# Rotary halves exchanged by VectorE, squares of two norms folded, and the convolution's norm one chunk later

## What was changed

The permutation on TensorE and ScalarE's copies of q and k go. VectorE reads the projected bank directly: it multiplies the upper half's partitions into the lower half's and the reverse (two operations on 64 partitions each, the sign now in the sine table), multiplies by the cosine, and frees the bank. This is done at chunks 4 to 7 instead of 7 to 10. VectorE adds the two halves of the convolution norm's squares, so that two blocks instead of four are summed on TensorE. It also adds the first three quarters of the pre-attention norm's squares, so that four blocks instead of eight are summed, all after chunk 29. The taps are spread to chunk 18 instead of 16, and the steps of the convolution's norm stand one chunk later.

```diff
@@ -87,7 +87,7 @@
 TAP_ORDER = [(w, k) for pair in ((0, 1), (2, 3)) for w in range(TAPS) for k in pair]
-TAP_STEPS = [4] * 2 + [12] * 3 + [8] * 4 + [8] * 6
+TAP_STEPS = [4] * 2 + [7] * 4 + [8] * 11
@@ -414,11 +413,6 @@
                     else:
                         project(c, A, H_O, 4, CB, first=2 * (c == CH_XO))
-                    if CH_K <= c < CH_K + 4:
-
-                        i = c - CH_K
-                        pe.wait_ge(s["qk_raw"], l * 4 + i + 1)
-                        mm(M[i][:], swap, qk[:, i * 512:(i + 1) * 512], start=True, stop=True).then_inc(s["swapped"], 1)
                     if c == 12:
@@ -446,19 +440,27 @@
                         m.then_inc(s["r_norm_sum"], 1)
                     if c == 18:
-                        pe.wait_ge(s["conv_tap"], (l + 1) * (TAPS * CB))
-                        column_sum(M[0][:, 0:S], cz, CB).then_inc(s["ln_mean"], 1)
-
                         pe.wait_ge(s["r_inverse"], l + 1)
                         for h in range(HEADS):
                             m = mm(M[2 + h // 2][:, (h % 2) * S:(h % 2 + 1) * S], ident[:, 32 * h:32 * h + 1].broadcast_to([P, P]),
                                    r_rms, start=True, stop=True)
                         m.then_inc(s["r_factor"], 1)
                     if c == 19:
-                        pe.wait_ge(s["ln_squares"], l + 1)
-                        column_sum(M[1][:, 0:S], tmp, CB).then_inc(s["ln_var"], 1)
-                    if CH_MIX < c <= CH_MIX + 3:
-                        norm_sum(M[2][:, 0:S], l * 3 + 1, (c - CH_MIX - 1,) if c < CH_MIX + 3 else (2, 3))
+
+                        pe.wait_ge(s["conv_tap"], (l + 1) * (TAPS * CB))
+                        column_sum(M[0][:, 0:S], cz, CB).then_inc(s["ln_mean"], 1)
+                    if c == 20:
+                        pe.wait_ge(s["ln_folded"], l + 1)
+                        column_sum(M[1][:, 0:S], tmp, 2).then_inc(s["ln_var"], 1)
+                    if c == CH_MIX + 3:
+
+                        pe.wait_ge(s["mix_squares_added"], l * 2 + 2)
+                        for k in (0, 1):
+                            mm(M[2][:, 0:S], ones, tmp[:, k * S:(k + 1) * S], start=k == 0, stop=False)
+                        pe.wait_ge(s["squares"], (l * 3 + 1) * 4 + 4)
+                        for k in (6, 7):
+                            m = mm(M[2][:, 0:S], ones, tmp[:, k * S:(k + 1) * S], start=False, stop=k == 7)
+                        m.then_inc(s["norm_sum"], 1)
                     if c == CH_XQ + 1:
@@ -730,7 +732,8 @@
             load_table(ACT.Sin)
             act.wait_ge(s["angle"], 1)
-            activate(sin[:], gates[:, 256:512], ACT.Sin)
+            activate(sin[0:P // 2], gates[0:P // 2, 256:512], ACT.Sin, scale=-1.0)
+            activate(sin[P // 2:P], gates[P // 2:P, 256:512], ACT.Sin)
             activate(cos[:], gates[:, 512:768], ACT.Sin).then_inc(s["sin_done"], 1)
             pairs_done = counter(act)
             for l in range(depth):
@@ -760,13 +763,6 @@
                         i = u - 1
                         round_piece(l, H_MEMN + i, b_hi[:, i * 1024:(i + 1) * 1024], qk[:, i * 1024:(i + 1) * 1024])
-                    if CH_Q <= u < CH_V:
-                        i = u - CH_Q
-                        if i == 0:
-                            act.wait_ge(s["part_split"], l * PIECES + H_MEMN + 2)
-                        copy(qk[:, i * 512:(i + 1) * 512], src[:]).then_inc(s["qk_raw"], 1)
-                        act.wait_ge(s["qk_raw"], l * 4 + i + 1)
-                        act.sem_inc(free, 1)
                     if CH_V <= u < CH_SG:
                         i = u - CH_V
@@ -808,6 +804,10 @@
                         load_table(ACT.Exp)
                     if u == CH_XO:
                         load_table(ACT.Sqrt)
+                    if u == 20:
+                        act.wait_ge(s["ln_var"], l + 1)
+                        root(rstd[:], M[1][:, 0:S], 2.0).then_inc(s["ln_root"], 1)
+                        load_table(ACT.Silu)
                     if u < CH_XO:
                         round_chunk(c, steps_done)
                     if u == 15:
@@ -821,15 +821,11 @@
                         load_table(ACT.Sqrt)
                         act.wait_ge(s["r_norm_sum"], l + 1)
                         root(r_rms, M[2][:, 0:S], 2.0).then_inc(s["r_root"], 1)
-                    if u == 18:
+                    if u == 19:
                         act.wait_ge(s["ln_centred"], l + 1)
                         activate(tmp[:, 0:1024], cz[:], ACT.Square, scale=(2 * CB * P) ** -0.5).then_inc(s["ln_squares"], 1)
-                    if u == 19:
                         load_table(ACT.Sqrt)
-                        act.wait_ge(s["ln_var"], l + 1)
-                        root(rstd[:], M[1][:, 0:S], 2.0).then_inc(s["ln_root"], 1)
-                        load_table(ACT.Silu)
                         round_piece(l, H_R, a_hi[:, 0:1024], r[:])
                     if u == 20:
                         act.wait_ge(s["ln_scaled"], l + 1)
@@ -1030,6 +1026,13 @@
                     ve.tensor_tensor(tmp[:, 0:512], tmp[:, 0:512], tmp[:, i * 512:(i + 1) * 512], ALU.add).then_inc(s["squares_added"], 1)
                     dve.wait_ge(s["squares_added"], l * 2 + i)
+                def add_mix_squares(i):
+
+                    dve.wait_ge(s["squares"], (l * 3 + 1) * 4 + i + 1)
+                    ve.tensor_tensor(tmp[:, 0:512], tmp[:, 0:512], tmp[:, i * 512:(i + 1) * 512], ALU.add
+                                     ).then_inc(s["mix_squares_added"], 1)
+                    dve.wait_ge(s["mix_squares_added"], l * 2 + i)
+
                 def scale_quarter(i):
                     for k in (2 * i, 2 * i + 1):
@@ -1068,16 +1071,19 @@
                         m.then_inc(s["z_made"], 1)
                         dve.wait_ge(s["z_made"], l * 2 + i + 1)
                         dve.sem_inc(bank_free[JOB[u] % RB], 1)
-                    if 7 <= u <= 10:
-                        i = u - 7
-                        dve.wait_ge(s["sin_done"], 1)
-                        dve.wait_ge(s["swapped"], l * 4 + i + 1)
+                    if CH_Q <= u < CH_V:
+
+                        i = u - CH_Q
+                        if i == 0:
+                            dve.wait_ge(s["sin_done"], 1)
+                        raw_heads = job(JOB[u])[:].rearrange("p (h t) -> p h t", h=2)
                         x = qk[:, i * 512:(i + 1) * 512].rearrange("p (h t) -> p h t", h=2)
                         y = tmp[:, i * 512:(i + 1) * 512].rearrange("p (h t) -> p h t", h=2)
-                        two = [P, 2, S]
-                        ve.tensor_tensor(y, M[i][:].rearrange("p (h t) -> p h t", h=2), sin[:].unsqueeze(1).broadcast_to(two),
-                                         ALU.mult)
-                        link(ve.tensor_tensor(x, x, cos[:].unsqueeze(1).broadcast_to(two), ALU.mult))
+                        for mine, other in ((slice(0, P // 2), slice(P // 2, P)), (slice(P // 2, P), slice(0, P // 2))):
+                            ve.tensor_tensor(y[mine], raw_heads[other], sin[mine].unsqueeze(1).broadcast_to([P // 2, 2, S]), ALU.mult)
+                        ve.tensor_tensor(x, raw_heads, cos[:].unsqueeze(1).broadcast_to([P, 2, S]), ALU.mult
+                                         ).then_inc(bank_free[JOB[u] % RB], 1)
+                        freed(dve, l, JOB[u])
                         ve.tensor_tensor(x, x, y, ALU.add).then_inc(s["rotated"], 1)
                     if u == 13:
                         dve.wait_ge(s["decay_in"], 16)
@@ -1092,12 +1098,6 @@
                         ve.reciprocal(r_rms, r_rms).then_inc(s["r_inverse"], 1)
                     if u == 18:
-                        dve.wait_ge(s["ln_mean"], l + 1)
-                        for k in range(CB):
-                            blk = cz[:, k * S:(k + 1) * S]
-                            m = ve.scalar_tensor_tensor(out=blk, in0=M[0][:, 0:S], scalar=-1.0 / (CB * P), in1=blk,
-                                                        op0=ALU.mult, op1=ALU.add)
-                        m.then_inc(s["ln_centred"], 1)
                         dve.wait_ge(s["r_factor"], l + 1)
                         for h in range(HEADS):
                             head = r[:, h * S:(h + 1) * S]
@@ -1107,6 +1107,14 @@
                         for i in range(2):
                             freed(dve, l, JOB[CH_SG] + i)
                         ve.tensor_tensor(r[:], r[:], sg[:], ALU.mult).then_inc(s["plain_ready"], 1)
+                    if u == 19:
+
+                        dve.wait_ge(s["ln_mean"], l + 1)
+                        for k in range(CB):
+                            blk = cz[:, k * S:(k + 1) * S]
+                            m = ve.scalar_tensor_tensor(out=blk, in0=M[0][:, 0:S], scalar=-1.0 / (CB * P), in1=blk,
+                                                        op0=ALU.mult, op1=ALU.add)
+                        m.then_inc(s["ln_centred"], 1)
                     if u == 20:
```

(22 more changed lines are left out.)

## The computation

```python
h = _rmsnorm(x, norm_mix_g[l]); u = h @ w_in[l]
q = _rotary(u[..., :o_q]...); k = _rotary(u[..., o_q:o_k]...); v = u[..., o_k:o_v]...
r = _retention(q, k, v)
r = r * lax.rsqrt(jnp.mean(r * r, axis=-1, keepdims=True) + EPS)
r = silu(u[..., o_v:o_g]) * (r * ret_norm_g[l])
y_conv = _conv_module(u[..., o_g:o_c], ...)   # a * sigmoid(g), 31 taps per channel, LayerNorm, silu, projection
x = x + (g_ret * (r @ w_ret_out[l]) + g_conv * y_conv) @ w_mix_out[l]
x = x + _cross_attention(_rmsnorm(x, norm_xattn_g[l]), _rmsnorm(mem, norm_mem_g[l]), ...)
x = x + _grouped_moe(_rmsnorm(x, norm_ffn_g[l]), ...)

# _rotary, with t1 and t2 the halves of a head's 128 features
return concatenate([t1 * cos - t2 * sin, t2 * cos + t1 * sin])
```

## Baseline

| | |
|---|---|
| median of 3 runs | 1123.11 us (1122.66 to 1124.71) |
| profiled execution | 1122.95 us, span 1121.0 us |
| PE busy | 1071.0 us, 96% of the span |
| DVE busy | 964.1 us, 86% |
| ACT busy | 765.3 us, 68% |
| 56 to 140 us of the span | PE 84.0 us busy, DVE 83.9, ACT 40.5 |
| TensorE's granted clock there | 1.00 |

### Its profile

How to read it: one execution, slowest core, us unless ns; L and a number is a source line. 1 busy time by engine, 2 the same in 40 slices (tenths; PEclk the granted TensorE clock), 3 DMA queues, 4 the chain that set the end, 5 groups by cost and what they waited for, 6 DMA issues and landing times.

```text
span 1121.0 us, 17903 instructions
## 1 busy us (share of the span) xinstructions
PE 1071.0 (96%) x6706; PEld 957.0 (85%) x6708; DVE 964.1 (86%) x1093; ACT 765.3 (68%) x843; POOL 0.2 (0%) x4
## 2 busy tenths in 40 slices
PE   5999999999999999999999999999989999999997
PEld 5999999988887787878789999998878878778786
DVE  6999977565799999999958998766658999999997
ACT  5634563554798888989744444645558898988884
POOL 0000000000000000000000000000000000000000
PEclk9999999999899999999999999999989999999999
DMA  9644445442599999999825453544319999999991
GB/s 381 245 152 165 160 133 184 153 145 76 213 388 371 382 372 391 398 387 372 361 75 189 153 176 124 170 172 153 109 41 350 397 396 379 376 381 379 384 398 43
DMA packets 40385, 287.88 MB, mean 257 GB/s; under 512 B 4480, under 2 KB 4736, under 8 KB 5632
## 3 DMA queue, kind: packets, MB, share of 16 engines
q1 hardware_dynamic: 40320, 287.00, 67.3%
HBM read 285.93 MB, written 1.05 MB: 256 GB/s over the span
## 4 chain that ended last, share of the span: by engine, by line
PE 76%; ACT 14%; DVE 5%; issue 3%; DMA 1%; ACTq 0%; SPq 0%; DVEq 0%
PE bank L375 11%; PE bank L377 10%; PE bank L376 10%; PE bank L620 9%; PE bank L621 8%; ACT whi L678 8%; PE bank L599 5%; PE bank L550 3%; PE bank L542 3%; PE bank L633 3%; PE bank L634 3%; ACT gates L678 2%; ACT L690 1%; PE bank L392 1%; PE bank L391 1%
## 5 line engine op out<-in xcount | busy, mean ns | idle before, releaser
L955 DVE TENSOR_TENSOR wlo<-raw,whi 128x2048 fp32r<-128x2048 f32 x268 | 603.6, 2286 | 66.7 <-ACT whi L678 65.2
L678 ACT ACTIVATE whi<-raw 128x2048 fp32r<-128x2048 f32 x268 | 508.5, 1914 | 75.0 <-PE bank L377 37.3
L375 PE MATMUL bank<-a_hi,whi 128*128 128x256 f32 x960 | 277.2, 289 | 5.6 <-DVE a_lo L955 5.4
L376 PE MATMUL bank<-a_lo,whi 128*128 128x256 f32 x960 | 272.2, 284 | 0.0
L377 PE MATMUL bank<-a_hi,wlo 128*128 128x256 f32 x960 | 272.2, 284 | 0.0
L375 PEld LDWEIGHTS bank<-a_hi,whi 128*128 128x128 f32 x960 | 184.2, 192 | 9.6 <-issue 4.5
L376 PEld LDWEIGHTS bank<-a_lo,whi 128*128 128x128 f32 x960 | 184.4, 192 | 1.2 <-issue 1.0
L377 PEld LDWEIGHTS bank<-a_hi,wlo 128*128 128x128 f32 x960 | 184.3, 192 | 0.0
L633 PE MATMUL bank<-whi,b_lo 128*128 128x512 f32 x256 | 109.8, 429 | 0.1
L634 PE MATMUL bank<-wlo,b_lo 128*128 128x512 f32 x256 | 100.6, 393 | 0.0
L1166 DVE SCALAR_TENSOR_TENSOR cz<-zp,vec,cz 128x256 f32<-128x256 f32 x240 | 97.7, 478 | 0.0
(11 more groups left out here) (212 smaller groups left out, 1642.1 us busy)
## 6 DMA issues: line engine op xcount, KB each, us to landing
raw<-experts_in SPq DMA_DIRECT2D x192, 1024.0 KB, 7.0
raw<-dense_in SPq DMA_DIRECT2D x76, 1024.0 KB, 5.0
qk<-mem_in SPq DMA_DIRECT2D x2, 1024.0 KB, 10.0
xT<-x_in SPq DMA_DIRECT2D x1, 1024.0 KB, 5.0
out<-tmp SPq DMA_DIRECT2D x4, 256.0 KB, 2.5
const<-constants_in SPq DMA_DIRECT2D x1, 730.5 KB, 6.3
const<-constants_in SPq DMA_DIRECT2D x1, 512.0 KB, 17.3
vec<-vectors_in SPq DMA_DIRECT2D x1, 282.0 KB, 6.6
```

The lines of the kernel that those rows point to most:

```text
L375: mm(out, hi[:, w], src[0][:, x], start=k == 0, stop=False)
L376: mm(out, hi[:, w], src[1][:, x], start=False, stop=False)
L678: return activate(out, src, ACT.Copy)
L955: return ve.tensor_tensor(out, src, hi.bitcast(F32), ALU.subtract)
```

## Forecast, written ahead of the run

TensorE was taken to set the pace in the dense chunks: 6.0 us shed less 2.5 us of waiting for the last tap, 3.5 us per layer, 7 us in two, so 1,116.0 us, range 1,111.5 to 1,120.0.

## Measured

Run time stayed within half a per cent, down by 0.23%.

The changed kernel takes 1120.86 us (median of 17 runs, 1119.26 to 1122.03) against 1123.28 us for the kernel before (17 runs on the same chip). The ratio is 0.9977, with a 95% interval of 0.9970 to 0.9984: about 2.4 us gained, a third of the 7 us forecast and outside the range. The profiled execution took 1120.86 us, its span is 1118.7 us.

What follows compares the result with a forecast made beforehand.

Steps and rivals of the forecast that it cites:

- 6.0 us of work shed: TensorE, per layer: exchanges 3.44 us, half the LayerNorm's squares sum 0.86, half the sum before the attention norm 1.73.
- The four exchanges: Permutations on TensorE in the rotary chunks: four of 0.86 us each removed, 3.44 us per layer.
- The price of VectorE's rotary: VectorE's rotary chunks: four operations instead of three, half the partitions costing as much as all, 2.5 us more in four chunks.
- The forecast's way to a slower kernel: VectorE: partition-crossing operations out of PSUM cost twice as much, 5.5 us more backlog per layer, 1,127 us; slower given 0.06.
- The wait for the last tap: TensorE, before the sum that follows the convolution's taps: waits some 2.5 us per layer for VectorE's last tap.
- an idle time of VectorE of 1.58 us: VectorE, in the work ahead of the last tap: about 1.1 us of its 1.58 us wait comes back.
- a later norm (0.4 us): Norm before the attention: one more addition ahead of its root, 0.4 us, about offset by the wait before the retention output.
- the wait ahead of the retention output: Before the retention output: this wait gives back about the 0.4 us that the later norm's addition costs.
- the expert stage moves forward with the dense stage: Expert stage: bound by transfers that start when dense chunks release their buffers, so it moves forward with the dense gain.

## Looking back

### Why the prediction was wrong

The main cause of the small gain: the taps of the convolution, multiply-adds on VectorE, end too late. VectorE comes to its last eight taps only behind the scaling of r and one remainder, and TensorE stands still for 3.2 us per layer ahead of the sum of the convolution norm's mean. Moving those eight taps ahead of the other work on VectorE, with no work added or taken away, brought the kernel from 1120.86 us to 1112.40 us. In the traces the stage around it is 3.9 us shorter in the first layer and 3.2 us in the second; a lead of 1.5 us was there before that stage began, behind a different clock at 18 to 21 us of the span.

The forecast had this wait in its sum, at 2.5 us per layer, and nothing else of weight: 6.0 us of work shed less 2.5. The step that failed is that cost. It was 3.2 us of wait per layer, 1.6 us of low clock behind it in the first layer, and some 0.6 us per layer of other waits that the forecast had set against each other.

Point by point:

- **That TensorE sheds some 6 us of work per layer was nearly right, at 5.7.** The four exchanges gave 3.12 us by chunk 16 (the retention norm's sum at 126.22 us instead of 129.34), against 3.44 forecast. The sum of the convolution norm's squares went from 1.73 to 0.88 us. Undoing the folded norm alone made the second layer's stage 1.07 us longer, with a norm that was 0.65 us shorter, so its sums were worth 1.72 us.
- **The price of VectorE's rotary was too low.** The forecast took an operation on half the partitions to cost as much as one on all, 0.6 us more per rotary chunk and 2.5 per layer. That held for the duration: 688 ns for 64 partitions by 512 columns, 686 for 128. But operations that read one half of the partitions and write the other did not overlap with their neighbours: each started when the one ahead of it had ended, 0.70 us after it started, where the first two of the old operations came 0.60 us apart. A rotary chunk got 0.91 us dearer, so 3.6 us per layer. Whether the crossing or the half width does this, no run tells apart. The forecast's way to a slower kernel, a doubled price, did not come about. The Trainium skill, "Vector Engine (DVE) Microarchitecture Reference", section 3.8 on the reshape front-end, says that an instruction of 33 to 64 partitions can write either half of the partitions. The trace agrees, as these operations do so.
- **The wait for the last tap was seen, but mis-sized:** 2.5 us forecast, 3.2 measured in each layer. The dearer rotary put 1.1 us more than forecast on VectorE's backlog. Two terms went the other way: an idle time of VectorE of 1.58 us went entirely, where 1.1 were forecast, and TensorE came 0.3 us later than forecast. The 0.4 us that are left were not traced.
- **What the wait does to TensorE's clock was missed.** In the first layer the granted clock went from 1.00 to 0.50, from 2.4 to 1.2 GHz, after 3.2 us of idle time; the sum of 1.73 us took 3.17, and the matmuls behind it 0.21 us each instead of 0.12. Needless products in the wait kept the clock at 1.00, and the way from the mean's sum to the squares' sum took 8.62 us instead of 10.25: 1.6 us. In the second layer the clock stayed up after the same wait. The Trainium skill, "TensorE: Matmul & The Clock Gate", Part 1, "What's actually happening", has the low clock as the resting state that activity lifts; the first layer's records agree, 0.50 right behind the idle time and 1.00 again within 5 us.
- **Waits behind it were netted too kindly.** The forecast set a later norm (0.4 us) against the wait ahead of the retention output that would go (0.76 us in each layer, and it did go). The norm got 0.65 us longer, as its additions and its last sums now follow one another after the last chunk: 3.37 us from the last addition to x to the root, 2.72 with the old sums. And TensorE now waits 0.73 and 0.72 us ahead of the convolution's projection (chunk 23), since the convolution's norm ends later. This too hangs on the late tap: with the taps moved ahead the wait was gone.

The sum for both layers from these numbers: 11.4 us of work less, minus 6.4 (two waits for the tap), 1.6 (clock), 1.3 (later norm), 1.45 (ahead of chunk 23), plus 1.5 (wait gone ahead of the retention output), gives 2.2 us; measured 2.4. In the first layer all of it cancelled: the pre-attention norm's root starts at 216.56 us, before at 216.58. The exchange by VectorE alone, with the norms left as they were, gave 1119.59 us against 1123.74 beside it, a gain whose interval overlaps that of the whole change. That the expert stage moves forward with the dense stage held: 1.6 us of lead at the second layer's norm were 2.3 us at the end of the span.

### What to carry to other kernels

When work goes from a full engine to one that is nearly full, find the next point where the first waits for the second, and look there at the second engine's program order: eight taps behind 5 us of work that could come later cost more than the whole change gained. Price the moved work by the time from one start to the next, taken from rows of the same kind, and not by the duration of an operation: the rotary was 0.91 us dearer per chunk, not 0.6. A wait of TensorE can have a price beyond its length where the granted clock falls behind it: here 1.6 us on top of 3.2, in one layer of two. Adding squares early on another engine saves TensorE work, but what is summed only after the last chunk lengthens the norm's own chain (0.65 us here).

### What was not expected of the hardware

The same wait of 3.2 us lowered TensorE's clock in the first layer (0.50 for some 3 us) and not in the second (1.00), in one execution. An operation of VectorE on half the partitions, reading PSUM on one half and writing SBUF on the other, took 688 ns for 512 columns, like one on all of them (686 ns), but started only when the one before it had ended: 0.70 us from start to start, where the first two of the old operations came 0.60 us apart.
